# One unbroken expert loop with the overflow as a half pair behind it, and attention with smaller key tiles and two output units begun during the second softmax

### Which function is being tuned?

```python
u = jnp.einsum('btd,dk->btk', h, P['w_in'][l])          # split into four mixers
mix = jnp.einsum('btk,kd->btd', jnp.concatenate([o_mla, o_hg, o_fn, o_swa], axis=-1), P['w_out'][l])
x = x + g1 * mix
...
# mixture of experts: 64 experts, 6 per token, D = 1024, D_EXPERT = 256
gate = jnp.sum(jax.nn.one_hot(idx, N_EXPERTS) * wts[..., None], axis=-2)
hid = (jax.nn.silu(jnp.einsum('btd,edf->btef', h, w_gate))
       * jnp.einsum('btd,edf->btef', h, w_up) * gate[..., None])
routed = jnp.einsum('btef,efd->btd', hid, w_down)
```

### What does the change do?

1. **Overflow.** `HALVES` is gone: one loop of 32 pairs. `rank` and `gatew` get two further columns for the first entry of the overflow list (expert, and 64, 128 or 192 as the rank at which this entry begins). The group of four experts that the last pairs of the loop gather for nobody in the kernel before now holds these tokens in its first 64 slots. Behind the loop stands a **half pair** that always runs: the gate product of this one expert on one half of the PE array and its up product on the other, 64 slots, weights through three more units of `ring` (`6 * NPAIR + 3`). An entry of the list stands for 64 further tokens of an expert (`NOV` = 3 per expert). Entries beyond the first are visited behind the half pair, with weights loaded into ring slots 0 to 2; if there is one entry or none, `over_visits` is passed over by an `If` on every engine. `over_w` and `any_context` are gone. The last scatter has 64 rows for each half of its output.
2. **Before the loop.** PE does the four gathers first (into banks 0 to 3, copied by ACT), then the transfer of the list, then the shared down product, which waits for `shid`. DVE builds the list between the two calls of `places`; its vectors have 192 elements in place of 64.
3. **Attention.** Keys: four products in two banks, on both halves of the array in turn. Scores of the first attention: the two row halves in turn. Chunk products: tiles of at most 64 keys (`KEY_TILES`), first for `n` = 4 to 7 and, behind a wait for `fn3_copied`, for 0 to 3; `keys_zeroed` is gone. DVE masks the first half before `softmax_div(0)` and the other behind it. The recurrence's outputs of one direction stand in one bank, so that one copy and one addition do for two each. PE begins both blocks of output unit 0 ahead of the transposes of the second probabilities, one block of unit 1 ahead of `values(1)` and the other behind it.

```diff
-        n += 6 * NPAIR
+        n += 6 * NPAIR + 3
-OUT_BANK = (2, 3, 4, 1, 6, 0, 2, 3)
-OF_BANK = (2, 3, 4, 1)
+OUT_BANK = (4, 1, 2, 3, 6, 0, 4, 1)
+OF_BANK = (2, 3)
+KEY_TILES = (((0, 32),), ((0, 64),), ((0, 64), (64, 32)), ((0, 64), (64, 64)))
...
-                wait(pe, "mq_copied", l, 1)
                 tr(ps[:, 4, 384:384 + HQ], krT[:, 0, :], HQ)
-                for h, bank in enumerate((4, 5, 0, 1)):
-                    m = mm(ps[0:NOPE, bank, 0:3 * T], wkv[:, h, 0:NOPE], ckvT[:].rearrange("p n t -> p (n t)"),
+                for h in range(MH):
+                    r = 64 * (h % 2)
+                    m = mm(ps[r:r + NOPE, 4 + h // 2, 0:3 * T], wkv[:, h, 0:NOPE], ckvT[:].rearrange("p n t -> p (n t)"),
                            start=True, stop=True)
...
-                wait(pe, "keys_zeroed", l, 1)
                 wait(pe, "qrot_used", l, 1)
-                wait(pe, "fn3_copied", l, 1)
...
+                for i in (1, 0):
+                    if i == 0:
+                        wait(pe, "fn3_copied", l, 1)
+                    for j in range(NCK):
+                        for n in range(4 * i, 4 * i + 4):
+                            for s_, w in KEY_TILES[j]:
+                                for r in range(2):
...
-                transpose_probs(1)
-
-                wait(pe, "o_sq", l, 1)
-                mm(B(1), C["mean_h"], Qt[:, 0:4, :].rearrange("p n t -> p (n t)"), start=True, stop=True)\
-                    .then_inc(S["o_mean"][0], 1)
...
                 unit_full(pe, UNIT_AT["out", l, 0])
+                wait(pe, "at_masked", l, 1)
+                wait(pe, "pv_copied", l, 1)
                 project(0, 0, (4, 5, 6, 7))
                 project(0, 1, (4, 5, 6, 7))
 
+                transpose_probs(1)
+
+                wait(pe, "o_sq", l, 1)
+                mm(B(3), C["mean_h"], Qt[:, 0:4, :].rearrange("p n t -> p (n t)"), start=True, stop=True)\
+                    .then_inc(S["o_mean"][0], 1)
+                unit_full(pe, UNIT_AT["out", l, 1])
+                wait(pe, "of_copied", l, 1)
+                project(1, 0, (4, 5, 6, 7))
+
                 values(1, lambda h, c: vM[:, (1, 2, 0)[c], h * MV:(h + 1) * MV])
+                wait(pe, "o_rstd", l, 1)
+                project(1, 1, (4, 5, 6, 7))
...
                 wait(pe, "hhi_done", l, 1)
                 wait(pe, "h_split", l, 1)
+                wait(pe, "sel_ready", l, 1)
+                for i in range(4):
+                    gather(0, i, 0, i)
+
+                wait(pe, "over_marked", l, 1)
...
                 wait(pe, "shid", l, 1)
...
-                for half, (lo, hi) in enumerate(HALVES):
-                    with pe.Fori(lo, hi, 1) as it:
...
+                with pe.Fori(0, LOOP, 1) as it:
+                    for p in range(PB):
+                        expert_pair(p, it)
+
+                left = visits_left(pe)
+
+                buf, last = (NPAIR // 2) % 2, UNIT_AT["experts", l] + 6 * NPAIR
...
+                for b in range(KB):
+                    for i in range(2):
+                        r = 64 * (1 - i)
+                        m = mm(ps[r:r + 64, 5, 0:DE], hslots[:, buf, b, 0:SLOTS], w[i][:, b, :], start=(b == 0), stop=(b == KB - 1))
...
+                wait(pe, "y_ready", l, NPAIR + 1)
+                scatter()
+                wait(pe, "hid_ready", l, NPE)
...
+                wait(pe, "hidT_copied", l, NPE)
+                unit_full(pe, last + 2)
+                w = slot(last + 2).rearrange("p (f n) -> p f n", f=2)
+                for f in range(2):
+                    for c in range(2):
+                        m = mm(ps[64 * c:64 * c + 64, 6, :], hidT[:, 0, f * SLOTS:(f + 1) * SLOTS], w[:, f, c * 512:(c + 1) * 512],
+                               start=(f == 0), stop=(f == 1))
+                used(m)
+
+                wait(pe, "slotT_ready", l, NPE + 1)
+                wait(pe, "y_ready", l, NPE + 1)
+                over_visits(pe, left, visit)
...
-                wait(pe, "y_ready", l, NPAIR + 1)
-                scatter(last=True)
```

More of the change, by code:

```diff
@@ L1003, in gather, with scatter @@
                     m.then_inc(S["gathered"][0], 1)
-                def scatter(last=False):
+                def scatter():
                     for b in range(KB):
@@ L1010, in scatter @@
                                    start=False, stop=False, skip_group_check=True)
-                        if last and b % 2:
-                            m.then_inc(S["sums_done"][0], 1)
                 FILLS = S["gathered"][1]
@@ L1028, in _ @@
                 used(m)
-                wait(pe, "sel_ready", l, 1)
-                for i in range(4):
-                    gather(0, i, l * FILLS + max(i - 2, 0), (4, 5, 6, 4)[i])
-                wait(pe, "over_marked", l, 1)
-                tr(ps[:, 7, 384:512], hT[:, 0, 0:P]).then_inc(V[l]["over_down"], 1)
-                mm(ps[:, 7, 256:384], C["ones"], over_diag[:], start=True, stop=True).then_inc(S["over_counted"][0], 1)
                 wait(pe, "over_listed", l, 1)
@@ L1122, in _ @@
                     tr(ps[:, 4, 0:VROWS], lvec_rows[:], VROWS).then_inc(S["vec_turned"][0], 1)
-                wait(pe, "y_ready", l, NPAIR + 1)
-                scatter(last=True)
+                for b in range(KB):
+                    r = 64 * (b // 4)
+                    for part in (y_hi, y_lo):
+                        m = mm(ps[:, b // 2, (b % 2) * TT:(b % 2 + 1) * TT], part[r:r + 64, (b % 4) * P:(b % 4 + 1) * P],
+                               slotT[r:r + 64, :], start=False, stop=False, skip_group_check=True)
+                    if b % 2:
+                        m.then_inc(S["sums_done"][0], 1)
             for b in range(KB):
@@ new lines, in _ @@
+                with act.Fori(0, LOOP, 1) as it:
+                    for p in range(PB):
+                        expert_pair(p, it)
+                wait(act, "over_listed", l, 1)
+                left = visits_left(act)
+                last = UNIT_AT["experts", l] + 6 * NPAIR
+                unit_done(act, last + 1)
+                fn(silu_g[0:SLOTS, 0:DE], ps[SLOTS:P, 5, 0:DE], ACT.Silu).then_inc(S["silu_done"][0], 1)
+                wait(act, "turned", l, NPE)
+                fn(hidT[:, 0, :], ps[:, 5, 0:P], ACT.Copy).then_inc(S["hidT_copied"][0], 1)
@@ L1370, in _ @@
+                unit_done(act, last + 2)
+                wait(act, "slotT_ready", l, NPE + 1)
+                fn(y_hi[:, 0:512], B(6), ACT.Copy, scale=gslot[:, 0:1]).then_inc(S["yhi_done"][0], 1)
+                over_visits(act, left, visit)
                 act.preload_act_table_set("natural_log_exp_and_others")
@@ L1676, in places @@
                         .then_inc(S["sel_ready"][0], 1)
-                for q in range(2):
-                    places(q, slice(q * GE, (q + 1) * GE), l * (NGRP + 2) + q + 1)
-                    if q == 0:
-                        wait(dve, "ssilu", l, 1)
-                        unit_done(dve, UNIT_AT["shared", l, 1])
-                        sig(v.tensor_tensor(hid[:], B(5), silu_g[:], ALU.mult), "shid")
-                v.scalar_tensor_tensor(over_gate[:], rank[:, :, 0:NE], float(SLOTS), gatew[:, :, 0:NE], ALU.is_ge, ALU.mult)
@@ new lines, in _ @@
+                wait(dve, "ssilu", l, 1)
+                unit_done(dve, UNIT_AT["shared", l, 1])
+                sig(v.tensor_tensor(hid[:], B(5), silu_g[:], ALU.mult), "shid")
+                places(1, slice(GE, 2 * GE), l * (NGRP + 2) + 2)
+                wait(dve, "over_counted", l, 2)
+                link(v.tensor_copy(over_f[:].rearrange("p i k -> p (i k)"), ps[:, 7, 256:256 + 2 * OVL]))
+                v.tensor_copy(over_list[:, 0:OVL], over_f[:, 0])
+                sig(v.tensor_scalar(over_list[:, OVL:], over_s[:, 1, NOV * NE - 1:], -1.0, 0.0, ALU.add, ALU.max), "over_listed")
@@ new lines, in _ @@
+                with dve.Fori(0, LOOP, 1) as it:
+                    for p in range(PB):
+                        expert_pair(p, it)
+                left = visits_left(dve)
+                wait(dve, "silu_done", l, NPE)
+                v.tensor_tensor(hid[0:SLOTS, 0:DE], ps[0:SLOTS, 5, 0:DE], silu_g[0:SLOTS, 0:DE], ALU.mult)\
+                    .then_inc(S["hid_ready"][0], 1)
+                wait(dve, "hidT_copied", l, NPE)
+                v.tensor_scalar(slotT[:], ps[:, 5, 256:512], 0.0, None, ALU.is_gt)
@@ L1742, in _ @@
+                v.tensor_reduce(gslot[:], ps[:, 5, 256:512], AX_X, ALU.max).then_inc(S["slotT_ready"][0], 1)
+                wait(dve, "yhi_done", l, NPE)
+                v.scalar_tensor_tensor(y_lo[:, 0:512], B(6), gslot[:, 0:1], y_hi[:, 0:512].bitcast(F32), ALU.mult, ALU.subtract)\
+                    .then_inc(S["y_ready"][0], 1)
+                over_visits(dve, left, visit)
                 if l + 1 < DEPTH:
```

394 lines of the change are left out of this document (213 added, 181 removed).

### What does the profiler show before the change?

How to read it: one execution, slowest core, us unless ns; L and a number is a source line. 1 busy time by engine, 2 the same in 40 slices (tenths; PEclk the granted TensorE clock), 3 DMA queues, 4 the chain that set the end, 5 groups by cost and what they waited for, 6 DMA issues and landing times.

```text
span 1512.6 us, 24939 instructions
## 1 busy us (share of the span) xinstructions
PE 1436.5 (95%) x10171; PEld 997.1 (66%) x10171; DVE 401.9 (27%) x782; ACT 303.0 (20%) x567; POOL 42.9 (3%) x79
## 2 busy tenths in 40 slices
PE   5999899999999799999989999999999979999996
PEld 2666778666666466666667678766666656666664
DVE  1231433222222022222234132522222212222223
ACT  2232420111111011111134141211111111111112
POOL 2100003000000000000000100000000000000000
PEclk9999999999999899999999989999999999999999
DMA  9999035999999599999979802389999987999991
GB/s 364 389 402 332 3 112 187 388 420 422 422 420 409 208 384 415 423 421 422 416 269 324 284 28 84 111 324 418 422 422 417 422 324 299 414 422 419 422 421 73
DMA packets 104067, 501.98 MB, mean 332 GB/s; under 512 B 8780, under 2 KB 46032, under 8 KB 48720
## 3 DMA queue, kind: packets, MB, share of 16 engines
q1 hardware_dynamic: 101488, 496.38, 81.8%
q0 software_dynamic: 2528, 4.88, 1.0%
HBM read 499.49 MB, written 1.74 MB: 331 GB/s over the span
## 4 chain that ended last, share of the span: by engine, by line
PE 92%; DMA 3%; ACT 2%; DVE 1%; issue 1%; SPq 0%; POOL 0%; DVEq 0%; ACTq 0%
PE ps L1080 29%; PE ps L1107 15%; PE ps L1002 9%; PE ps L1009 8%; PE ps L714 4%; PE ps L917 4%; PE ps L594 4%; PE ps L724 3%; PE ps L604 2%; PE ps L977 2%; DMA ring<-in_w_in 1%; PE ps L1044 1%; DMA ring<-in_w_ada 1%; PE ps L1061 1%; PE ps L758 1%
## 5 line engine op out<-in xcount | busy, mean ns | idle before, releaser
L1080 PE MATMUL ps<-ring,hslots 128*64 128x256 f32 x4096 | 453.1, 379 | 8.3 <-issue 5.9
L1080 PEld LDWEIGHTS ps<-ring,hslots 128*64 128x64 f32 x4096 | 297.5, 137 | 178.7 <-issue 43.6
L1107 PE MATMUL ps<-ring,hidT 128*64 128x512 f32 x1024 | 233.8, 598 | 0.0
L1002 PE MATMUL ps<-sel,h_hi 128*128 128x256 f32 x544 | 147.8, 306 | 0.0
L1107 PEld LDWEIGHTS ps<-ring,hidT 128*64 128x64 f32 x1024 | 67.8, 136 | 118.2 <-issue 109.6
L1002 PE MATMUL ps<-sel,h_lo 128*128 128x256 f32 x544 | 135.3, 282 | 0.0
L1009 PE MATMUL ps<-slotT,y_hi 128*128 128x256 f32 x528 | 130.0, 284 | 5.1 <-DVE y_lo L1738 5.1
L1009 PE MATMUL ps<-slotT,y_lo 128*128 128x256 f32 x528 | 130.0, 284 | 0.0
L1738 DVE SCALAR_TENSOR_TENSOR y_lo<-ps,gslot,y_hi 128x1024 fp32r<-128x1024 f32 x64 | 82.2, 1284 | 176.3 <-ACT y_hi L1364 176.3
L1002 PEld LDWEIGHTS ps<-sel,h_hi 128*128 128x128 f32 x544 | 103.1, 190 | 24.7 <-issue 24.6
L1722 DVE TENSOR_TENSOR hid<-ps,silu_g 128x256 f32<-128x256 f32 x64 | 27.2, 425 | 344.8 <-ACT silu_g L1353 344.8
(11 more groups left out here) (321 smaller groups left out, 1244.8 us busy)
## 6 DMA issues: line engine op xcount, KB each, us to landing
ring<-in_moe_w_gate SPq DMA_DIRECT2D x128, 1024.0 KB, 7.8
ring<-in_moe_w_up SPq DMA_DIRECT2D x128, 1024.0 KB, 9.5
ring<-in_moe_w_down SPq DMA_DIRECT2D x128, 1024.0 KB, 11.1
ring<-in_w_ada SPq DMA_DIRECT2D x48, 1024.0 KB, 11.8
ring<-in_w_in SPq DMA_DIRECT2D x18, 1024.0 KB, 10.5
ring<-in_w_out SPq DMA_DIRECT2D x8, 1024.0 KB, 10.1
ring<-in_sh_w_gate SPq DMA_DIRECT2D x2, 1024.0 KB, 9.8
ring<-in_sh_w_up SPq DMA_DIRECT2D x2, 1024.0 KB, 11.6
```

The source lines that it names most:

```text
L1002: m = mm(o, part[:, g, b * P:(b + 1) * P], sel01[:, buf, g, :], start=(n == 0), stop=(n == 3))
L1080: m = mm(ps[64 * e:64 * e + 64, 5, h * DE:(h + 1) * DE], hslots[:, buf, b, at:at + SLOTS], w[:, b, :], start=(b == 0), stop=(b == KB - 1))
L1107: m = mm(ps[64 * e:64 * e + 64, 6 + c, :], hidT[:, f, 64 * e:64 * e + 64], w[:, f, c * 512:(c + 1) * 512], start=(f == 0), stop=(f == 1))
```

### How long did it take before?

| | |
|---|---|
| median of 3 runs | 1514.52 us (1512.78 to 1517.49) |
| the profiled execution | 1514.39 us, span of its instructions 1512.6 us |
| PE (TensorE matmul) busy | 1436.5 us, 95% of the span |
| DVE, ACT, POOL busy | 401.9, 303.0, 42.9 us |
| mean granted TensorE clock | 0.979 of full speed |
| HBM read | 499.49 MB, 331 GB/s over the span |
| the chain that ended last | PE 92%, DMA 3%, ACT 2%, DVE 1%, issue 1% |

### What happened to the run time?

The edit saved 4.4% of the run time.

The changed kernel takes 1447.36 us (median of 4 runs, 1445.44 to 1450.04), the kernel before beside it 1513.76 us. The ratio is 0.9558 with a 95% interval of 0.9534 to 0.9582, so the change saves 66 us. The forecast was 1450 us.

What follows compares the result with a forecast made beforehand. PE was taken to bind, busy 95% of the 1512.6 us span. -58.1 + 17.2 - 4.8 - 18.8 = -64.5 gave a span of 1448.1, with 1.8 us around it 1449.9: forecast 1450 us, own range 1441 to 1461.

Steps and rivals of the forecast that it cites:

- Visits: Expert loop, once per layer: PE's rests of 30.48 and 27.16 us and two slower pairs go, -58.1 us.
- Half pair: End of each layer, on PE's path: 2 x 8.4 + 0.4 = +17.2 us, bounds 14.2 and 26.
- load and `If`: Behind the loop: register load and branch over the visits, 1.5 us a layer, bounds 0 and 5.9.
- Router: Before the loop: gathers and loop no longer wait, loop starts 2.4 us earlier; -4.8 us in all, bounds -2 and -6.
- count matmul: Router stage: one count matmul less, 0.2 us.
- Attention: Attention stage: earlier first transposes and PE's hole before the second filled, 7.7 + 11.1 = -18.8 us, bounds -12 and -23.
- A visit remains: Rival: an expert has more than 128 tokens, so a visit runs behind the half pair, 1532 us; chance 0.02.
- The loop meets the DMA: Rival: 6.29 MB take 15.3 us instead of 14.98, PE runs late in the unbroken loop, 1470 us; chance 0.07.
- The end of the layer stalls: Rival: load, branch and half clock cost 6 us a layer rather than 1.5, 1459 us; chance 0.14.
- Attention gives back little: Rival: clock stays low through short matmuls, or `keep_causal(1)` delays `softmax_div(0)`; 10 us less gain, 1460 us; chance 0.15.

Runs made afterwards that it cites:

- before_no_visits: The kernel before with the visits taken out, its two half loops kept and no half pair added: 1455.28 us, ratio 0.9606.
- after_again: The changed kernel unchanged, run once more on the same chip as three other runs, as their measure: 1448.56 us, ratio 0.9575.
- gathers_last: The changed kernel with the router stage's old order, shared down product first, then the four gathers: 1454.43 us, ratio 0.9600.
- tail_filled: The changed kernel with the last pair's scatter split into the half pair's waits and the `If` passed before `y_ready`: 1445.30 us, run again 1445.44.
- tail_early: The kernel with the split last scatter, plus the first layer's work on the next layer's vectors moved earlier: 1445.59 us, ratio 0.9545.
- high_part_only: The changed kernel with the low parts left out of the loop's scatter, eight matmuls less a pair: 1435.49 us (one run).
- units_late: The changed kernel with the first blocks of output units 0 and 1 behind the second transposes and `values(1)` again: 1461.25 us, ratio 0.9656.

### Why was the prediction right?

By its own steps, forecast against measured:

- **Visits**: -58.1, measured -58.36. `before_no_visits` gives the same alone (58.1 in its loops, 58.9 by the medians). All from two gaps and two slower pairs in the chain.
- **Half pair**: +17.2, measured +17.29. In layer 1 the forecast had 9.5 + 1.5 = 11.0 us from the last down product to the last scatter, and the profile has 723.54 to 734.58, 11.04. That is a sum of errors which cancel: load and `If` cost 0.67 and 0.52 us, not 1.5. In their place most items were longer: transposes 0.76 against 0.35, down 1.96 against 1.79, scatter 2.11 against 1.9, `y_hi` and `y_lo` 0.70 and 0.76 against 0.60 and 0.64; and the transposition of `lvec`, 0.22, stands in front. Half a form cost more than half: `y_lo` takes 1.28 us in full and 0.76 halved, `y_hi` 1.12 and 0.70. Shorter were the copy (0.35 with its hand-overs, against 0.55) and the hand-overs around `y_hi` and `y_lo` (0.05 against 0.2). The forecast's split, 8.8 in layer 1 and 8.4 in layer 2, came out as 8.41 and 8.88, and as 8.44 and 8.00 in `after_again`: the sum is 16.4 to 17.3, within 0.8 us of the forecast. The Trainium skill (Runtime: NRT & Kernel Launch, Instruction fetch mechanics) had spoken for the upper part of the bounds, by a fetch behind a taken branch; the trace has 0.67 and 0.52 us there in all, and no run here shows a fetch by itself.
- **Router**: -4.8, measured -5.63 between the kernels; `gathers_last` gives 2.36 per layer for the order, the forecast 2.2 (and 0.2 for the count matmul). The list was ready in time.
- **Attention**: -18.8, measured -19.20. The keys' products take 1.44 us instead of 2.72: -1.28, forecast -1.36. In layer 1 the first transposes start 1.91 us earlier in the stage (forecast 1.9) and still run mostly at half clock; the scores behind lose 0.4 us, which the forecast had not; from there on 5.4 are saved (5.7): 7.1 in all against 7.7. In layer 2 the transposes start 4.2 us earlier in the stage (4.3), the scores save 1.1 (1.0), the rest 5.6 (5.8), and the first transposes at full clock another 1.2, which the forecast had only in its bounds. That is the 1.0 by which layer 2 beat it. So -19.20 against -18.8 is again a sum of two errors, 0.6 short in one layer and 1.0 over in the other.
- **What was right by luck**: some 3.5 us of layer 2's 12.1 are a place of the clock's fall in the one profiled execution of before (80.46 against 77.00 and 76.93 in the two other profiles of the same attention code). The forecast read it as a property of the kernel: it counted the 2.4 us by which the transposes started behind their probabilities as a wait that the change removes. Had the profile of before drawn the other case, the same working would have given some 3.5 us less. The medians can't settle it: of the runs without a profile only the time and the mean clock are known.

**The rivals.** *A visit remains*: excluded by the counts, its price 1529 measured against 1532. *The loop meets the DMA*: no, but with only 0.07 us a pair to spare. *The end of the layer stalls*: 0.67 us and 0.52 instead of 6. *Attention gives back little*: no; PE's clock stayed at 1.00 through the 192 short chunk products of layer 2 in both profiles of the changed kernel, and in one of two of `tail_filled` it did not, which cost 2.3 us in its stage and not 10.

### What carries over to other kernels?

When a periodic chain is interrupted, the interruption is worth the gap between its beats and nothing else: two lines of the chain gave 58 us to within 0.3. When work is moved to fill a wait, subtract up to the next chain behind, not the whole length of the one that ended last (`tail_early`); and before a difference of 2 to 3 us in a stage is put down to an edit, look whether the granted clock falls at the same instruction in a second profile of the same kernel. If a loop bound by PE is to be made shorter, first find the DMA's own beat, as `high_part_only` does, and read it from the steady part of the loop: 14.91 against 14.98 us a pair here. Only 0.5% can be had there, and 1.7% of the loop with what the full ring gives at its start.

### What did the runs show of the hardware?

- **The clock's fall is not fixed to the instruction.** Identical programs had the granted clock 1.00 or 0.50 over the same 42 matmul records, and 2.3 us of difference in one stage, of which one run had paid 1.7 us in the stretch ahead. The last norm has the same (L1185: 5.51 and 4.33 us in two profiles of the changed kernel), and so has the end of layer 1: in the changed kernel the last scatter ran at 1.00 and the clock fell to 0.50 behind it; in `gathers_last` and `units_late`, with the same code there, the last scatter took 3.03 us at 0.50, and the ends of the layers 1.2 to 1.3 us more.
- **Row halves in turn**: the 24 score records of 64 rows by 128 columns, alternating between the upper and lower half of the array, took 1.54 us in the chain of the second run of `tail_filled` (its L837), 64 ns each, against 106 ns one after the other. The eight key records, on the two column halves in turn, took 1.44 us against 2.72.
- **The DMA at its limit**: 422 GB/s over 60 us with 1 MB units on one queue, in a kernel that waits for it and in one that does not.
- **A branch passed over behind a wait**: 0.67 and 0.52 us of "issue"; passed before the wait, 0.14 us in layer 2; the register load behind the loop took nothing that the chain shows.
